# Convolution taps in rounds over two blocks, and new order tables, in a two-layer streaming encoder

### What does this kernel compute?

```python
def causal_conv(u, hist, w):                     # CONV_W = 4, 1536 channels
    T = u.shape[1]
    up = jnp.concatenate([hist.astype(u.dtype), u], axis=1)
    y = up[:, 0:T] * w[0]
    for j in range(1, CONV_W):
        y = y + up[:, j:j + T] * w[j]
    return jax.nn.silu(y), up[:, -(CONV_W - 1):]
...
def ab_layer(...):                               # layer 0
    z = rms_norm(h, norm_g) @ w_in
    a_q, a_k, a_v, a_g, b_qkv, b_g, b_beta, b_alpha = split_cols(z, AB_WIDTHS)
    ...
    o_a = o_a.reshape(Bn, T, A_WIDTH) * jax.nn.silu(a_g)
    c, new_hist = causal_conv(b_qkv, conv_hist, conv_w)
    bq, bk, bv = jnp.split(c, 3, axis=-1)
    ...
    o_b, s_new = gated_delta_rule(bq, bk, bv, beta, g, s0.astype(f32), chunk)
    o_b = rms_norm(o_b, o_norm).astype(h.dtype).reshape(Bn, T, B_WIDTH) * jax.nn.silu(b_g)
    y = h + jnp.concatenate([o_a, o_b], axis=-1) @ w_out
...
def pool_layer(...):                             # layer 1
    u, gate = z[..., :C_WIDTH], z[..., C_WIDTH:]
    ...                                          # trailing means over 2, 4, 8, 16 positions
    y = h + (mixed * jax.nn.silu(gate)) @ w_out
```

### What does the change do?

The three taps on VectorE are no longer a step per block. The new step `TP.u.c.p.r` takes round r of the pair p of blocks (2p and 2p + 1): tap r of the first block, then tap r of the second. Three such rounds make a pair. Each tap still waits for the tap of its own block, which is now two instructions back. The ring `yv` gets a fourth row in a tile of its own, since two rows are in work at a time, and `dve_tap` counts in the new sequence (`n_tap`). ScalarE now waits for the SiLU of four blocks before. The same 288 taps on the prompt and 36 on the sample are run.

```diff
+    def n_tap(k):
+        return 3 * k + (3 if k % 2 else 5)
...
-        yv = [EA[:, 4008 + 256 * i:4264 + 256 * i] for i in range(3)]
+        yv = [EA[:, 4008 + 256 * i:4264 + 256 * i] for i in range(3)] + [T("yv3", [128, 256])[:]]
...
-                free[b] = (dve_tap, 3 * n_cv(u, c, j))
+                free[b] = (dve_tap, n_tap(n_cv(u, c, j) - 1))
...
             def CA(u, c, b):
                 k = n_cv(u, c, b) - 1
-                if k > 2:
-                    e.wait_ge(dve_silu, k - 2)
+                if k > 3:
+                    e.wait_ge(dve_silu, k - 3)
...
-            def CA(u, c, b):
-                k = n_cv(u, c, b) - 1
-                e.wait_ge(act_tap, k + 1)
...
-                for j in range(3):
-                    w = P("convw")[:, (4 * c + b) * 4 + j:(4 * c + b) * 4 + j + 1]
-                    if j:
-                        e.wait_ge(dve_tap, 3 * k + j)
...
-                        e.scalar_tensor_tensor(out=yv[k % 3], in0=bank[bk][:, j:j + 256], scalar=w, in1=yv[k % 3], op0=ALU.mult, op1=ALU.add).then_inc(dve_tap)
+            def TP(u, c, p, r):
+                for b in (2 * p, 2 * p + 1):
+                    k = n_cv(u, c, b) - 1
+                    w = P("convw")[:, (4 * c + b) * 4 + r:(4 * c + b) * 4 + r + 1]
+                    if r:
+                        e.wait_ge(dve_tap, 3 * (k - b % 2) + 2 * r - 1 + b % 2)
+                    else:
+                        e.wait_ge(act_tap, k + 1)
...
+                        bk, = home["PC", u, c, b]
+                        e.scalar_tensor_tensor(out=yv[k % 4], in0=bank[bk][:, r:r + 256], scalar=w, in1=yv[k % 4], op0=ALU.mult, op1=ALU.add).then_inc(dve_tap)
...
 ORDER_DVE = """
-NB.0 NB.1 CA.0.0.0 CA.0.0.1 CA.0.0.2 CB.0.0.0 CB.0.0.1 CA.0.0.3 CB.0.0.2 CB.0.0.3 NB.2 CA.1.0.0 CA.1.0.1 CA.1.0.2 CB.1.0.0
+NB.0 TP.0.0.0.0 TP.0.0.0.1 TP.0.0.0.2 TP.0.0.1.0 CB.0.0.0 NB.1 CB.0.0.1 TP.0.0.1.1 TP.0.0.1.2 NB.2 PK.0 MX PN.0 TP.1.0.0.0
```

More of the change, by code:

```diff
@@ new lines @@
+O.1.0:7 O.1.1:2 AV.13.1:4 PC.8.1.0:0 OC.2.0:7 AS.14.0.0:3 PC.8.1.1:6 PK.16:2 AC.12:4 O.2.0:7 LR.4.32:3 PC.8.1.2:3 SA.3.1:06
+PC.8.1.3:4 G.14.0:7 O.2.1:0 PC.8.2.0:3 AS.14.0.1:4 AS.14.1.0:0 AS.14.1.1:1 OC.2.1:4 G.13.1:6 AT.15:0 PC.8.2.1:5 G.14.1:2
+PC.8.2.2:4 AC.13:1 SB.3.1:70 PC.8.2.3:3 AS.15.0.0:5 LX.4.32:17 AV.14.0:0 AV.14.1:6 AS.15.0.1:5 AS.15.1.0:1 AS.15.1.1:0 G.15.0:7
+AT.16:5 LC1.4:6 AV.15.0:1 G.16.0:0 G.15.1:5 AC.14:4 LC2.4:3 AS.16.0.0:6 AV.15.1:1 DT.5.0:2 DT.5.1:3 DW.4.0:7 DW.4.1:4 O.3.0:6
@@ new lines @@
+DW.5.1:5 O.6.1:3 EO.0.0:4 OC.4.1:6 DT.6.1:1 EO.0.1:2 EG.1.0:7 SA.5.0:36 O.7.0:4 E2.2:1 EG.1.1:2 EU.2.0:1 EM.1.0:0 EU.2.1:7
+DG.6.0:5 DY2.6:3 E2.3:0 SB.5.0:61 O.7.1:7 EP.1.1:3 EP.2.0:0 DG.6.1:6 DK.6.0:15 EM.1.1:3 O.8.0:2 DK.6.1:64 EO.1.0:0 EP.2.1:3
+SA.5.1:15 EO.1.1:6 L1.6:4 EG.2.0:3 EM.2.0:1 EG.2.1:0 SB.5.1:65 EU.3.0:4 LR.6.2:7 O.8.1:2 EM.2.1:6 LX.6.2:54 DV.6:7 EU.3.1:3
+LR.6.4:0 EG.3.0:1 LX.6.4:54 EO.2.0:7 EO.2.1:0 LR.6.8:6 E2.4:5 EP.3.0:2 EP.3.1:4 LX.6.8:36 EG.3.1:7 OC.5.0:0 LR.6.16:3 EU.4.0:6
@@ L212 @@
+DG.5.0 DY3.5 SA.4.1 DK.5.0 DK.5.1 L1.5 ON.4.0 ON.4.1 E1.0 KD.5.0 E1.1 KD.5.1 SA.5.0 E1.2 DY2.6 E1.3 DG.6.0 DY3.6 KD.6.0 KD.6.1
+SA.5.1 DK.6.0 DK.6.1 L1.6 ON.5.0 E1.4 ON.5.1 SA.6.0 E1.5 DY2.7 DY3.7 DG.7.0 SA.6.1 E1.6 ON.6.0 DK.7.0 DK.7.1 L1.7 ON.6.1 KD.7.0
+SA.7.0 KD.7.1 E1.7 E1.8 DY2.8 DY3.8 DG.8.0 E1.9 ON.7.0 E1.10 SA.7.1 DK.8.0 DK.8.1 L1.8 ON.7.1 KD.8.0 KD.8.1 E1.11 SA.8.0 E1.12
 SA.8.1 ON.8.0 E1.13 ON.8.1 WL.5 E1.14 E1.15 E1.16
@@ L1069, in CA @@
                     e.wait_ge(act_u, c + 1)
-                    e.activation(out=seq(yv[k % 3]), in_=ubS(c)[:, b, :, 3:19], func=AF.Copy, scale=w).then_inc(act_tap)
+                    e.activation(out=seq(yv[k % 4]), in_=ubS(c)[:, b, :, 3:19], func=AF.Copy, scale=w).then_inc(act_tap)
                     return
@@ L1075, in CA @@
                     e.activation(out=uhist[:, 4 * c + b, :], in_=bank[bk][:, 256:259], func=AF.Copy).then_inc(act_u)
-                e.activation(out=yv[k % 3], in_=bank[bk][:, 3:259], func=AF.Copy, scale=w).then_inc(act_tap)
+                e.activation(out=yv[k % 4], in_=bank[bk][:, 3:259], func=AF.Copy, scale=w).then_inc(act_tap)
             def CB(u, c, b):
                 k = n_cv(u, c, b) - 1; W = span(u)
-                e.wait_ge(dve_tap, 3 * k + 3)
+                e.wait_ge(dve_tap, n_tap(k))
                 if k > 1:
                     e.wait_ge(dve_silu, k - 1)
-                e.activation(out=thv[k % 2][:, 0:W], in_=yv[k % 3][:, 0:W], func=AF.Tanh, scale=0.5).then_inc(act_th)
+                e.activation(out=thv[k % 2][:, 0:W], in_=yv[k % 4][:, 0:W], func=AF.Tanh, scale=0.5).then_inc(act_th)
             def PQ(t):
```

333 lines of the change are left out of this document (162 added, 171 removed).

### What did one profiled run look like?

How to read it: one execution, slowest core, us unless ns; L and a number is a source line. 1 busy time by engine, 2 the same in 40 slices (tenths; PEclk the granted TensorE clock), 3 DMA queues, 4 the chain that set the end, 5 groups by cost and what they waited for, 6 DMA issues and landing times.

```text
span 877.6 us, 25690 instructions; the slowest of 8 cores (846.6 to 877.6 us)
## 1 busy us (share of the span) xinstructions
PE 708.1 (81%) x8524; PEld 500.5 (57%) x8611; DVE 585.7 (67%) x1336; ACT 496.9 (57%) x983; POOL 225.5 (26%) x287
## 2 busy tenths in 40 slices
PE   1366886678878888888988932999999999999986
PEld 1144554457557556656766721666666685766654
DVE  0287775978888788878988842358567468545443
ACT  3237755468776858857665823565555574545431
...
DMA packets 39829, 87.83 MB, mean 100 GB/s; under 512 B 7503, under 2 KB 12879, under 8 KB 37910
## 3 DMA queue, kind: packets, MB, share of 16 engines
...
## 4 chain that ended last, share of the span: by engine, by line
PE 49%; DVE 17%; issue 13%; DMA 11%; ACT 5%; POOL 2%; DVEq 1%; SPq 1%; ACTq 0%; POOLq 0%
PE psb L602 15%; PE psb L597 7%; DVE t_EA L1316 7%; PE psb L621 6%; PE psb L944 4%; DMA hd<-t_hx 4%; DMA t_Wab<-wab 4%; DMA t_EA<-hd 3%; PE psb L793 2%; DVE t_EA L1324 2%; PE psb L1009 1%; PE psb L752 1%; PE psb L808 1%; PE psb L953 1%; PE psb L813 1%
## 5 line engine op out<-in xcount | busy, mean ns | idle before, releaser
L602 PE MATMUL psb<-t_Wab,t_EA 128*128 128x512 bf16 (+3 forms) x775 | 173.6, 371 | 21.1 <-DMA t_Wab<-wab 4.8
L1316 DVE SCALAR_TENSOR_TENSOR t_EA<-psb,t_par,t_EA 128x256 f32<-128x256 f32 x288 | 136.0, 481 | 38.8 <-ACT t_EA L1076 17.7
L597 PE MATMUL psb<-t_EA,t_Wab 128*128 128x128 bf16 (+1 forms) x2272 | 134.0, 217 | 5.2 <-DVE t_gA L1365 1.5
L597 PEld LDWEIGHTS psb<-t_EA,t_Wab 128*128 128x128 bf16 x2272 | 126.1, 98 | 10.0 <-issue 7.5
L602 PEld LDWEIGHTS psb<-t_Wab,t_EA 128*128 128x128 bf16 (+1 forms) x816 | 77.6, 101 | 94.0 <-issue 27.8
L621 PE MATMUL psb<-t_EA,t_Wab 128*128 128x259 bf16 x768 | 116.2, 304 | 11.0 <-DVE t_EA L1316 3.1
L621 PEld LDWEIGHTS psb<-t_EA,t_Wab 128*128 128x128 bf16 x768 | 78.3, 108 | 38.0 <-issue 19.0
L1076 ACT ACTIVATE t_EA<-psb,t_par 128x256 f32<-128x256 f32 x96 | 45.0, 472 | 41.2 <-PE psb L621 41.0
L1657 POOL TENSOR_TENSOR t_r<-t_r,t_half 128x10 f32<-128x10 f32 (+1 forms) x17 | 34.0, 2003 | 131.0 <-DVE t_r L1331 131.0
L1083 ACT ACTIVATE t_EA<-t_EA 128x256 f32<-128x256 f32 (+1 forms) x108 | 42.1, 396 | 28.0 <-DVE t_EA L1316 11.2
L1124 ACT ACTIVATE t_EA<-psb,t_negM 128x512 bf16<-128x512 f32 (+2 forms) x72 | 45.9, 653 | 16.4 <-PE psb L679 16.0
...
## 6 DMA issues: line engine op xcount, KB each, us to landing
t_hx<-xp SPq DMA_DIRECT2D x32, 256.0 KB, 3.1
hd<-t_hx SPq DMA_DIRECT2D x32, 256.0 KB, 3.5
t_EA<-hd SPq DMA_DIRECT2D x16, 512.0 KB, 3.8
yp<-t_EA SPq DMA_DIRECT2D x16, 512.0 KB, 2.7
t_EA<-xp SPq DMA_DIRECT2D x15, 512.0 KB, 3.8
...
rd<-t_EA SPq DMA_DIRECT2D x21, 256.0 KB, 2.2
cd<-t_EA SPq DMA_DIRECT2D x16, 256.0 KB, 2.7
```

Source lines behind the costliest of these rows:

```text
L597: i = e.matmul(bank[b][:, c * NT:(c + 1) * NT], lhsT=W[:, k, c * 128:(c + 1) * 128], rhs=xT[:, k, 0:NT], start=(k == 0), stop=(k == 7))
L602: i = e.matmul(bank[b][0:NT, 0:n], lhsT=xT[:, k, 0:NT], rhs=W[:, k, 0:n], start=(k == 0), stop=(k == 7))
L1316: e.scalar_tensor_tensor(out=yv[k % 3], in0=bank[bk][:, j:j + 256], scalar=w, in1=yv[k % 3], op0=ALU.mult, op1=ALU.add).then_inc(dve_tap)
```

### What were the times without the change?

| | |
|---|---|
| Median of 3 runs | 875.85 us (875.53 to 878.69) |
| Span of the profiled execution, slowest core (core 4) | 877.6 us |
| Spans of the eight cores | 846.6 to 877.6 us |
| TensorE busy, share of the span | 708.1 us, 81% |
| VectorE | 585.7 us, 67% |
| ScalarE | 496.9 us, 57% |
| GpSimd | 225.5 us, 26% |

### What happened to the run time?

Faster: a run takes 5.2% less time than it did.

The changed kernel takes 829.71 us at the median (827.10 to 834.49, 4 runs), against 875.69 before (4 runs). The ratio is 0.948, with a 95% interval of 0.944 to 0.952. It is 46 us faster, where the prediction had 28.

The account below looks back on a forecast made before the run. VectorE and TensorE share the convolution, neither filling it; the stage change leaves TensorE nearly idle; afterwards TensorE alone limits. Taps 20 + stage change 0 + moved work 8 = 28; 877.6 - 28 = 849.6, less 1.75: 848 us, range 826 to 878.

Parts of the forecast that it names:

- rival A: Convolution stage: VectorE alone sets the pace to 486 us, so 38 + 8 = 46 us less, 830 us; chance 0.14.
- stage change: Last gate matmuls to E2.0: earlier weight loads but a delayed store, 39.4 against 40.5 us, taken as 0; 8 faster to 10 slower.
- Taps in rounds: VectorE in the convolution: independent taps start 0.39 apart, not 0.59, freeing 38 us, of which 20 reach the end; bounds 16 and 38.
- what the taps free is late on TensorE next: Convolution, 180 to 486 us: TensorE is as busy as VectorE; the reason for taking 20 us, near the lower end.
- the lower view: Convolution's chain: 120 taps on the path, two of three dependent, so 80 x 0.20 = 16 us gained.
- Work moved into the gap: TensorE ahead of E2.0: inversion steps and three O run while it would be idle, 8 us gained; bounds 0 and 10.
- C: Convolution: a pair holds two banks to the end, about 1.5 us later a pair; 884 us at half of them; chance 0.14.
- B: Convolution: taps bring nothing at the stage's end, only the 8 us are left, 868 us, or 876; chance 0.16.
- The rule of the Trainium skill: VectorE taps: by it a round would cost what a block costs, term 0; the trace row disagreed by 0.20 a tap.
- the signs named: Profile after: six taps about 2.4 us, chain share below a tenth, gate near 483, gap 32 to 50, TensorE 8 to 10 less.
- E2: Layer 1's step that ends the stage change; TensorE's busy time after it was to be 8 to 10 us less.
- that sign of being wrong: Stage change: the prediction is wrong if another core, not core 4, sets the time by a stage change of its own.

Follow-up runs that it names:

- new tables, blocks: Changed kernel's tables with the taps block by block again, each waiting for the one ahead; 848.6 us (0.963) beside the changed kernel's 835.0, 846.0 us in an earlier group.
- the cap: New tables with taps by blocks, plus a block's convolution matmuls waiting until the taps of the block two before are done (nine prompt blocks free); 898.8 us (1.022).
- its undoing: Changed kernel with layer 1's first E2 back ahead of unit 5's inversion, so the moved TensorE work goes behind E2 again; 851.9 us (0.970).

### Why was the prediction right, and where it was not?

The way held, and 830 lies inside 826 to 878. But it lies there because rival A was given room: the forecast's own range, 836 to 862, missed it. That range doesn't follow from its terms either. The taps' bounds of 38 and 16, half of the stage change's bounds and the 8 us give 826 to 857. The size was off: 28 forecast, 46 measured, mainly by the first stage.

**Taps in rounds: 20 forecast for the first stage, 37.7 measured there, and not for the reason given.** The step as the prediction put it, "what the taps free is late on TensorE next", was right for the rounds. The starts 0.39 and 0.59 apart came out as read from the earlier trace rows, and the time freed on VectorE became 13.3 us at the last gate (478.36 - 465.03) and 13.6 in the time. That is below the 20 taken, and below the 16 of the lower view. Two things made it less. With the new tables other work already stands between many taps: in the blocks 163 of the prompt's taps start 0.59 behind the tap ahead, where it was 192 before, and next to none in the rounds. So the rounds free 163 x 0.20 = 33 us there and not 38. And the lower view counted a tap on the chain as worth its whole 0.20; a likely reason that it isn't is that something else is late next. What the step missed is the other part. All five tables were drawn anew, and for the first stage the prediction priced that at nothing. With the taps as before, the tables alone brought the last gate from 496.2 to 478.4. These two parts, 17.9 and 13.3 at the medians of the cores, make 31.2 of the 37.7; the rest is what the slowest cores and the two chips differ by.

Where in the stage, by the first convolution matmul of each unit (us, median over the cores; before from the first group, the other two side by side):

| | unit 1 | 2 | 3 | 4 | 5 | 6 | 7 | 8 | last gate |
|---|---|---|---|---|---|---|---|---|---|
| before | 41.8 | 103.6 | 177.3 | 236.1 | 279.7 | 337.4 | 391.7 | 434.1 | 496.2 |
| new tables, blocks | 35.4 | 108.3 | 166.4 | 225.4 | 270.0 | 323.3 | 370.7 | 415.8 | 478.4 |
| new tables, rounds | 36.8 | 107.4 | 165.2 | 222.6 | 264.6 | 316.7 | 362.2 | 404.4 | 465.0 |

The rounds gain about 2 us a unit from unit 3 on, out of about 4 that they free (33 over 8 units). The tables gain in jumps: 6 ahead of unit 1, 16 in unit 2, 4 and 7 in units 5 and 6, and they lose 11 in unit 1 and 3 in unit 7. On TensorE of the slowest cores this is the account from unit 1's first convolution matmul to the last gate, before, with the new tables in blocks, and after:

```profile
42.00:503.00 461.00, 376.25 (x4469) 276.20 (x4509) 372.89 (x898) 306.20 (x636) 128.62 (x140) 0.91 0.32 81
```

```profile
35.00:480.00 445.00, 373.78 (x4495) 273.08 (x4494) 361.90 (x887) 294.10 (x634) 127.26 (x140) 0.92 0.36 90
```

```profile
36.00:465.00 429.00, 366.75 (x4483) 271.14 (x4484) 350.15 (x887) 293.65 (x633) 127.01 (x139) 0.93 0.37 93
```

It starts 5 to 6 us earlier, idles 62.3 us in place of 84.8, and is busy 9.5 us less for the same work, at a granted clock of 0.93 in place of 0.91. In blocks it idles 71.2, so most of the idle time that went away went with the tables. (Some 40 matmul records are missing from the trace before, so its busy time is a little too short there and its idle time too long.) Which of the tables' moves closes which gap stays open. What goes with the tables, and was seen to, is the lead: when a block's matmuls begin, 1.57 earlier blocks on the mean still have taps to come with the new tables and 0.79 before (counted from the starts and ends in the traces). ScalarE then waits for its matmuls about 10 times in place of 53. But the lead isn't the whole account: with the cap it is still 0.89 in units 2 to 8, above the 0.79 of the kernel before, and the last gate comes 30 us later than there.

**The stage change: 0 forecast, 0.8 measured**, along the path named, but with terms that missed and cancelled, which is luck. The store of `O.3.0` fell into the backlog and took 12.77 (the prediction had 21.6, and 13 to 14 as the better bound), 8.8 less. Against that, this store was issued 6.4 us behind the gate and not 3.5, the second took 4.38 and not 3.5, the `AC` stores 6.39 and not 3, and the norm with the wait ahead of `E2` 3.9 and not 3. The rows came in 4.12. On the cores that had a short stage change before (18 us) it is now 36 to 41, and the median rose by 12.6. That doesn't show in the time, since the slowest core had a long one already.

**Work moved into the gap: 8 forecast, at most 10, and 12.1 measured** on the slowest cores, 14 to 17 at the medians of the cores in the three runs of the changed kernel (321.4 to 318.8 against 335.4). Work moved there does shorten the rest, as its undoing shows (18.8 us), which gives back more than was won. The term was undersized. In the kernel with the old tables and rounds, whose trace has the full number of matmuls behind `E2` (3920), TensorE is busy there for 318.02 us. The changed kernel has 3684 and 306.45. The moved work is 11.6 us, not 10. Why its undoing costs more than this stays open, as said above.

**The rivals.** A had 830 us, the measured time, and its reason was wrong: VectorE doesn't set the pace throughout, since 33 us of its time brought 13. That its number was met is luck: the tables brought what its taps did not. C has some support: on the old tables the rounds, at half of the pairs and with the first block's taps moved back, made the kernel slower. With the new tables nothing of it shows, which fits the prediction's point against it, that they put other work between the taps and deal the banks anew. B fell with the rounds' 13.6 us. The rule of the Trainium skill in "VectorE: DVE Perf Modes", section "The DRAIN you can't avoid", that the next operation waits until the pipe is empty, doesn't hold for the taps in rounds. The same section says that a next operation which isn't held starts earlier, and the trace agrees with that: the same instructions in the same order start 0.59 apart when each waits for the one ahead, and 0.39 apart when it waits for the one before that.

**Of the signs named**, six taps in 2.43, the taps' share below a tenth, the gap within 32 to 50, the late store and the early rows came as said. TensorE's busy time after `E2` fell by 6.2 us in the two traces (312.68 to 306.47), but 45 matmul records are missing there from the one before, and against the full trace it is the 11.6 above. Core 2 is now the slowest in place of core 4, with a stage change no longer than that of others (39.7, where the cores have 36.4 to 40.7), so that sign of being wrong did not come. The last gate came at 465 and not near 483. Read alone, that would have spoken for rival A, whose 38 us end at 465 too. Only the kernels that have one of the two parts told them apart.
